# The distance bias of differential attention, loaded in query order and read backwards

## The diff under test

The rows of 384 are built with distance m - 127 in place of 255 - m. Loaded with partition q starting at element q, they stand in the queries' order, with the keys falling. They are loaded into BIAS itself. The four matmuls with `flip`, the four copies by ScalarE, and `flip` in the loaded constants are gone, and VectorE reads BIAS with a negative step. Two of the three matmuls ahead of the first weights go to bank 6 and bank 7 in turn instead of bank 7 alone.

```diff
-    dist = np.maximum(255 - m, 0)
+    dist = np.maximum(m - 127, 0)
...
-    onehot = ((bucket[None, :] == np.arange(32)[:, None]) & (m[None, :] <= 255)).astype(np.float32)
-    dead = np.broadcast_to(np.where(m > 255, -1e30, 0.0).astype(np.float32), (8, 384))
+    onehot = ((bucket[None, :] == np.arange(32)[:, None]) & (m[None, :] >= 127)).astype(np.float32)
+    dead = np.broadcast_to(np.where(m < 127, -1e30, 0.0).astype(np.float32), (8, 384))
...
-        EYE = sb("EYE", [P, 320])
+        EYE = sb("EYE", [P, 192])
...
-                yield SETUP + 14
-                g.wait_ge(s_hank, 16)
-                for c in range(2):
-                    for b in range(2):
...
-                        mm(PS[:, 6 + b, :], flip, U(3)[:, 512 * j:512 * j + 512], True, True).then_inc(s_set_m, 1)
-                    yield SETUP + 15
...
-            for n in (512, 512, 256):
-                mm(PS[:, 7, 0:n], SM[:, 0:P], SM[:, 0:n], True, True)
+            for b, n in ((6, 512), (7, 512), (7, 256)):
+                mm(PS[:, b, 0:n], SM[:, 0:P], SM[:, 0:n], True, True)
...
-                yield SETUP + 14
-                for j in range(4):
-                    g.wait_ge(s_set_m, 2 + j)
-                    g.wait_ge(s_set_v, 11)
-                    act(U(8)[:, 512 * j:512 * j + 512], PS[:, 6 + j % 2, :]).then_inc(s_set_a, 1)
...
-                bias = BIAS[:, h:h + 1, :]
+                bias = BIAS[:, h:h + 1, ::-1]
                 g.wait_ge(s_qk, h + 1)
-                g.wait_ge(s_set_a, 6)
+                g.wait_ge(s_hank, 16)
...
-                g.dma_start(U(3).rearrange("p (h n) -> p h n", h=8), hank).then_inc(s_hank, 16)
+                g.dma_start(BIAS, hank).then_inc(s_hank, 16)
```

More of the change, by code:

```diff
@@ L37, in shape_constants @@
     ident = np.eye(P, dtype=np.float32)
-    flip = np.ascontiguousarray(ident[::-1])
     m = np.arange(384)
-    dist = np.maximum(255 - m, 0)
+    dist = np.maximum(m - 127, 0)
     nf = np.maximum(dist, 1).astype(np.float32)
@@ L52, in shape_constants @@
     counts = np.broadcast_to(counts.astype(np.float32).reshape(1, 64), (P, 64))
-    return {"c_eye": np.concatenate([ident, flip, counts], 1).astype(np.float32),
+    return {"c_eye": np.concatenate([ident, counts], 1).astype(np.float32),
             "c_hot": np.ascontiguousarray(onehot), "c_dead": np.ascontiguousarray(dead),
@@ L180, in build @@
         PS = ctx.enter_context(nc.psum_tensor("PS", [P, 8, 512], F32))
-        ident, flip = EYE[:, 0:P], EYE[:, P:2 * P]
+        ident = EYE[:, 0:P]
         def U(k, n=1):
@@ L1155, in setup_task @@
                 act(lb_exp, lb_exp, ACT.Exp).then_inc(s_set_a, 1)
-                yield SETUP + 14
-                for j in range(4):
-                    g.wait_ge(s_set_m, 2 + j)
-                    g.wait_ge(s_set_v, 11)
-                    act(U(8)[:, 512 * j:512 * j + 512], PS[:, 6 + j % 2, :]).then_inc(s_set_a, 1)
-                    if j == 1:
-                        yield SETUP + 15
             def mem_task():
@@ L1876, in pool_task @@
                     src, done = windows[w], done + full
-                early = EYE[:, 256:320]
+                early = EYE[:, P:P + 64]
                 tmp = stat("pool_tmp", 32).rearrange("p (c t) -> p c t", c=2)
```

## The computation

```python
dist = q_pos[:, None] - k_pos[None, :]
bias = jnp.transpose(rel_bias[t5_causal_bucket(dist)], (2, 0, 1)).astype(jnp.float32)
s = jnp.einsum('bhmqd,bhmkd->bhmqk', q_blk, kt).astype(jnp.float32) * scale + bias[None, :, None]
s = jnp.where(dist >= 0, s, -jnp.inf)
```

## Where the time went without the edit

| what | value |
|---|---|
| median time | 2796.59 us |
| the profiled execution, its time | 2796.74 us |
| its span in the trace | 2794.9 us |
| granted TensorE clock, mean | 0.999 of full speed |
| TensorE matmul busy | 2772.2 us, 99% of the span |
| VectorE busy | 1742.4 us, 62% |
| ScalarE busy | 1391.1 us, 50% |
| chain of work that ended last: share of TensorE, of VectorE | 97%, 2% |

### One profiled run, no edit

One profiled execution on the slowest core, in us unless ns is written; L12 is line 12 of the kernel. 1 busy time (PEld: TensorE's weight loads), 2 busy tenths in 40 slices (PEclk: granted clock), 3 DMA queues, 4 the chain that ended last, 5 costly groups with the idle time before them and its releaser, 6 DMA issues.

```text
span 2794.9 us, 39183 instructions
## 1 busy us (share of the span) xinstructions
PE 2772.2 (99%) x16204; PEld 2374.8 (85%) x16204; DVE 1742.4 (62%) x1985; ACT 1391.1 (50%) x1705; POOL 66.6 (2%) x55
## 2 busy tenths in 40 slices
PE   9999999999999999999999999999999999999998
PEld 7888888888888888888888887888888888888887
DVE  6778866565545655567778744556566555565566
ACT  6666554564444443445546545554454444443443
POOL 0000000000000000000011000000000000000000
PEclk9999999999999999999999999999999999999999
DMA  8555455555555555555555555565655555655554
GB/s 323 188 166 174 152 192 171 172 197 191 192 190 186 190 197 192 191 189 172 192 169 175 174 193 166 176 205 192 196 186 190 188 192 180 201 190 195 189 188 158
DMA packets 144434, 525.34 MB, mean 188 GB/s; under 512 B 16080, under 2 KB 16640, under 8 KB 143616
## 3 DMA queue, kind: packets, MB, share of 16 engines
q1 hardware_dynamic: 142528, 514.71, 55.6%
q0 software_dynamic: 1440, 7.88, 0.8%
q10 hardware_dynamic: 288, 0.24, 0.0%
HBM read 520.66 MB, written 2.11 MB: 187 GB/s over the span
## 4 chain that ended last, share of the span: by engine, by line
PE 97%; DVE 2%; issue 0%; ACT 0%; DMA 0%; POOL 0%; SPq 0%; DVEq 0%; POOLq 0%; ACTq 0%
PE PS L523 96%; DVE X L1533 1%; PE PS L526 0%; DVE AR L1527 0%; DVE RL L1527 0%; DMA AR<-in_x_turned 0%; DVE A_HL L1533 0%; ACT RH L1037 0%; ACT SP L1037 0%; POOL ST L2192 0%; DVE AR L1735 0%; ACT A_HL L1037 0%; DVE B_HL L1533 0%; DVE AR L1530 0%; ACT L1037 0%
## 5 line engine op out<-in xcount | busy, mean ns | idle before, releaser
L1527 DVE TENSOR_TENSOR RL<-RAW,RH 128x1024 fp32r<-128x1024 f32 x954 | 1157.0, 1225 | 808.8 <-ACT RH L1037 807.5
L1037 ACT ACTIVATE RH<-RAW 128x1024 fp32r<-128x1024 f32 (+1 forms) x962 | 1005.6, 1057 | 859.6 <-PE PS L523 843.1
L523 PE MATMUL PS<-A_HL,RH 128*128 128x512 f32 x2896 | 696.6, 392 | 5.9 <-DVE A_HL L1533 5.5
L523 PE MATMUL PS<-RH,A_HL 128*128 128x512 f32 x2112 | 660.1, 391 | 0.0
L523 PEld LDWEIGHTS PS<-A_HL,RH 128*128 128x128 f32 x2896 | 529.3, 188 | 111.2 <-issue 3.6
L523 PEld LDWEIGHTS PS<-RH,A_HL 128*128 128x128 f32 x2112 | 396.5, 188 | 82.9 <-issue 0.7
L523 PE MATMUL PS<-B_HL,RH 128*128 128x512 f32 x1856 | 444.4, 391 | 0.9 <-DVE B_HL L1533 0.9
L523 PE MATMUL PS<-RL,A_HL 128*128 128x512 f32 x1056 | 410.9, 389 | 0.0
L523 PEld LDWEIGHTS PS<-B_HL,RH 128*128 128x128 f32 x1856 | 340.9, 188 | 67.0 <-DVE B_HL L1533 1.2
L523 PEld LDWEIGHTS PS<-A_HL,RL 128*128 128x128 f32 x2896 | 372.4, 191 | 16.9 <-DVE RL L1527 1.2
L523 PE MATMUL PS<-A_HL,RL 128*128 128x256 f32 x2896 | 383.3, 284 | 0.0
(11 more groups left out here) (112 smaller groups left out, 868.0 us busy)
## 6 DMA issues: line engine op xcount, KB each, us to landing
RAW<-in_stream SPq DMA_DIRECT2D x959, 512.0 KB, 4.0
X<-in_x SPq DMA_DIRECT2D x4, 512.0 KB, 7.0
AR<-in_mem SPq DMA_DIRECT2D x4, 512.0 KB, 7.0
AR<-in_mem_turned SPq DMA_DIRECT2D x4, 512.0 KB, 5.6
out_x<-X SPq DMA_DIRECT2D x8, 256.0 KB, 2.7
AR<-in_x_turned SPq DMA_DIRECT2D x3, 512.0 KB, 8.4
AR<-scratch POOLq DMA_DIRECT2D x1, 1024.0 KB, 9.7
AR<-in_mix_post_g POOLq DMA_DIRECT2D x1, 1024.0 KB, 8.5
```

Of the source, the lines that this page charges most:

```text
L523: return g.matmul(o, l, r, start=start, stop=stop, skip_group_check=True)
L1037: return g.activation(o, i, f, bias=bias, scale=scale, accum_out=accum)
L1527: return g.tensor_tensor(o, a, b, f)
```

## Expected

The prediction took TensorE to bound the kernel where the change acts. It subtracted 3.4 us for the displaced matmuls from 2796.6 us, giving 2793.2 us, 8 times in 10 between 2790.8 and 2795.6 us.

## On the chip

New time over old: 0.9987, so close to no change.

The changed kernel took 2793.36 us (median of 20 runs, 2792.14 to 2794.58), the kernel before 2797.12 us (20 runs, 2796.32 to 2799.08). The ratio is 0.9987, 95% interval 0.9981 to 0.9993: faster by 0.13%, clear of the spread. The two profiled executions have spans of 2791.4 and 2794.9 us, both at a granted TensorE clock of 0.999.

A forecast was written before the change was run, and what follows sets the result against it.

The forecast's parts named there:

- TensorE bounds the kernel there, and work of the other engines doesn't count: Between 44 and 226 us TensorE has no visible idle stretch; ScalarE or VectorE work counts only if TensorE waits for it.
- The four matmuls displace 3.4 us: Two groups with the reversed identity, at 74.25 and 78.74 us on TensorE, displace 1.72 us each, both about 3.4 us.
- The reversed read costs what the forward one does: VectorE's bias additions, read with a negative step, were expected to stay at 685 and 415 ns.
- The way to a slower kernel: Negative step halves VectorE's rate in bias additions, 8.8 us more; TensorE waits for most, about 2800 us; no separate chance.
- The gain isn't given back where VectorE is the tight engine: From 226 to 259 us VectorE's queue starts from slots TensorE releases, so it should move forward with the rest.
- The bias is there in time, and the rest of the edit moves nothing: Bias lands near 60 us, before the first head, adding no wait; smaller constants and the other bank should move nothing.

## Afterwards

### Why the prediction was right

The main cause: the change takes four float32 matmuls of 128x512 with the reversed identity out of the queue of TensorE, the engine that bounds the kernel, and the kernel gets faster by their time. Before, it took 59.18 us from TensorE's first transposition of row scales to its first of an attention head; after, 55.66 us. Put back alone, with nobody using their products, the four matmuls made that stretch 59.18 us again and the kernel took 2796.74 us; before it was 2796.95 us on the same chip.

- **TensorE bounds the kernel there, and work of the other engines doesn't count.** Right. The copies by ScalarE, put back alone, left the kernel at 2793.18 us; the changed kernel takes 2793.36 us. ScalarE is busy 30.5 of the 55.4 us from 44 to 99.4 us in the changed kernel, and TensorE all of them.

- **The four matmuls displace 3.4 us.** Right but for 0.1 us. It was read for one pair of them from when the next matmuls start, not from the length of the records, which overlap their neighbours, and taken twice. The stretch and the span both became 3.5 us shorter, and the medians of 20 runs differ by 3.8 us; with the four put back the time rose by 3.4 us. The medians are the coarser measure: that of the kernel before was 2797.12 us over these 20 runs, 2796.59 us over the first three of them and 2796.95 us over 27 others. With sixteen matmuls the stretch grew by 13.7 us, 0.86 us each, which is the figure of the prediction (3.4 / 4); with four it is 0.88 us each. The page "FP8 and Floating Point Precision" of the Trainium skill says, under TensorE Precision Notes, that true float32 takes four passes through the array. The trace agrees nearly in the time: the matmuls with the model's weights, of a rounded type and as wide, follow each other at 0.23 us, and 0.86 us is 3.7 times that. It shows two records for each such matmul, and no passes.

- **The reversed read costs what the forward one does.** Right: the bias additions of two heads took 683 and 415 ns backwards (128x512 and 128x256), and 684 and 416 ns with the step turned forward in the otherwise same kernel, which gives the keys each other's bias and took 2793.42 us. The prediction read 685 and 415 ns from groups of which the first mixes six bias additions with eight others of the same form; that changed nothing. The way to a slower kernel, a negative step that halves VectorE's rate, did not happen. "VectorE: DVE Perf Modes" of the Trainium skill says under "Mode 1× (REGULAR) — the baseline" that this mode makes no assumptions on strides and takes float32 and PSUM operands; an addition that keeps its time with the step turned agrees with that.

- **The gain isn't given back where VectorE is the tight engine.** Right. From 226 to 259 us VectorE was busy 30.27 of 33 us and TensorE idled 1.2 us; in the changed kernel the same work stands 3.5 us earlier with the same busy times. The chain that ended last passes through VectorE there; TensorE's matmuls that wait 1.24 us for it start at 258.89 us before and at 255.30 us after, so this work moved with the rest. That it did so because its queue starts from slots that TensorE releases fits these times and the chain, which comes to VectorE from TensorE; no run tried it alone. From the first head to the end both kernels take 2692 us.

- **The bias is there in time, and the rest of the edit moves nothing.** Right. The load of the bias landed at 50.4 + 8.6 = 59.0 us, and VectorE's first bias addition starts at 83.59 us. The smaller constants and the other bank of an early matmul were not tried alone, but the kernel with only the four matmuls put back has both of them and took 2796.74 us, with the stretch of 59.18 us that the kernel before has. Together with the reversed read they are worth nothing that these runs show.

### What to carry to other kernels

Where one engine is busy all the time, price an edit by the start-to-start time that its instructions take on that engine, and check that what follows hangs on that engine, not on a transfer or another engine with its own pace. A permutation that TensorE made with a reversed identity in float32 went away here at no cost elsewhere, because the table could be built in the other order and VectorE read it with a negative step in the same time. To see where a small gain arises, measure between landmarks that both traces have; a difference of 0.13% shows there more clearly than in the totals.

### What the runs showed of the hardware beside that

A float32 matmul of 128x128 by 512 columns stands in the trace as two records of 592 ns, 0.43 us apart, so each costs 0.86 us of TensorE while its records claim 1.18 us. Its weight loads stand apart too: from the third load of a pair of such matmuls on, the load queue is idle 0.24 us ahead of each, up to the second load behind the pair. Here in the kernel before:

```profile
74.03 0.41 PEld L523 LDWEIGHTS PS<-AR,EYE 128*128 128x128 f32 x2
...
74.68 0.19 PEld L523 LDWEIGHTS PS<-AR,EYE 128*128 128x128 f32 x1 [0.24 <-issue]
75.11 0.19 PEld L523 LDWEIGHTS PS<-AR,EYE 128*128 128x128 f32 x1 [0.24 <-issue]
```

The execution's start varies more than the rest: TensorE's first transposition of the row scales came between 43.6 and 44.5 us in the six profiles, while the time from there to the first head was 55.6 or 55.7 us in all three kernels that have no such matmuls and 59.2 us in both that have four.
